# A fused transformer layer on eight cores: three adaLN weight units moved to the end of the weight stream and multiplied on TensorE

**Trace summary.** One profiled execution on the slowest core, in us unless ns is written; L12 is line 12 of the kernel. 1 busy time (PEld: TensorE's weight loads), 2 busy tenths in 40 slices (PEclk: granted clock), 3 DMA queues, 4 the chain that ended last, 5 costly groups with the idle time before them and its releaser, 6 DMA issues.

```text
span 852.3 us, 6799 instructions; the slowest of 8 cores (842.0 to 852.3 us)
## 1 busy us (share of the span) xinstructions
PE 692.4 (81%) x2516; PEld 424.2 (50%) x2516; DVE 567.0 (67%) x483; ACT 316.8 (37%) x335; POOL 5.0 (1%) x18
## 2 busy tenths in 40 slices
PE   7778977999999999897777768658658887778866
PEld 2533333369857785332455545345335544455443
DVE  3857765747567583517768876676676667677586
ACT  4241010131311120104274544444536556566475
POOL 1000000000000000000000000000000000000000
PEclk9768977688787999998698898789789999999998
DMA  9999999989999999999999999999999999999992
GB/s 277 345 340 347 333 340 346 342 241 342 340 345 343 328 347 341 344 329 346 343 345 330 350 342 348 328 343 341 342 343 340 340 344 338 339 343 340 341 303 91
DMA packets 40758, 281.04 MB, mean 330 GB/s; under 512 B 4563, under 2 KB 4691, under 8 KB 7126
## 3 DMA queue, kind: packets, MB, share of 16 engines
q1 hardware_dynamic: 40480, 279.82, 96.8%
q10 hardware_dynamic: 246, 0.79, 0.3%
HBM read 280.07 MB, written 0.52 MB: 329 GB/s over the span
## 4 chain that ended last, share of the span: by engine, by line
DMA 58%; PE 27%; DVE 6%; SPq 4%; ACT 3%; issue 1%; DVEq 0%; ACTq 0%
DMA raw<-w_dn 23%; DMA raw<-w_ada 18%; DMA raw<-w_up 13%; PE ps L1060 5%; DMA raw<-w_uk 4%; PE ps L1001 4%; PE ps L1024 3%; SPq L325 3%; DVE split L819 3%; PE ps L942 2%; ACT split L510 2%; PE ps L1113 2%; DVE acc L640 2%; PE ps L1114 2%; PE ps L964 2%; PE ps L1037 2%
## 5 line engine op out<-in xcount | busy, mean ns | idle before, releaser
L819 DVE TENSOR_TENSOR split<-raw,split 128x2048 fp32r<-128x2048 f32 x107 | 244.5, 2291 | 117.6 <-ACT split L510 117.4
L510 ACT ACTIVATE split<-raw 128x2048 fp32r<-128x2048 f32 x107 | 204.0, 1912 | 169.8 <-DMA raw<-w_up 106.1
L640 DVE SCALAR_TENSOR_TENSOR acc<-raw,csil,acc 128x1024 f32<-128x1024 f32 x176 | 225.9, 1283 | 55.1 <-DMA raw<-w_ada 47.8
L1113 PE MATMUL ps<-split,h_parts 128*128 128x512 f32 x192 | 93.2, 486 | 67.8 <-DVE split L819 64.8
L1113 PE MATMUL ps<-split,small 128*128 128x512 f32 x252 | 103.0, 409 | 38.5 <-DVE split L819 38.5
L1114 PE MATMUL ps<-split,small 128*128 128x512 f32 x252 | 98.6, 391 | 0.0
L1113 PEld LDWEIGHTS ps<-split,h_parts 128*128 128x128 f32 x192 | 44.4, 231 | 99.1 <-issue 65.7
L1114 PE MATMUL ps<-split,h_parts 128*128 128x512 f32 x192 | 88.1, 459 | 0.0
L1113 PEld LDWEIGHTS ps<-split,small 128*128 128x128 f32 x252 | 47.3, 188 | 64.1 <-issue 55.8
L942 PE MATMUL ps<-raw,feat 128*128 128x512 f32 x128 | 69.5, 693 | 0.0
L1131 PE MATMUL ps<-raw,feat 128*64 128x512 f32 x128 | 58.8, 603 | 0.0
(11 more groups left out here) (164 smaller groups left out, 567.9 us busy)
## 6 DMA issues: line engine op xcount, KB each, us to landing
raw<-w_ada SPq DMA_DIRECT2D x96, 1024.0 KB, 30.2
raw<-w_up SPq DMA_DIRECT2D x64, 1024.0 KB, 33.0
raw<-w_dn SPq DMA_DIRECT2D x60, 1024.0 KB, 33.7
raw<-w_wo SPq DMA_DIRECT2D x16, 1024.0 KB, 22.6
raw<-w_uq SPq DMA_DIRECT2D x6, 1024.0 KB, 21.8
feat<-xt SPq DMA_DIRECT2D x4, 1024.0 KB, 11.5
raw<-w_cq SPq DMA_DIRECT2D x4, 1024.0 KB, 32.5
raw<-w_ckv SPq DMA_DIRECT2D x4, 1024.0 KB, 33.2
```

Of the source, the lines that this page charges most:

```text
L510: A(parts_of(x)[0], src, ACT.Copy).then_inc(hi_done, 1)
L640: op_ = V.scalar_tensor_tensor(out=to, in0=src[:, k], scalar=csil[:, 0, row:row + 1], in1=to, op0=ALU.mult, op1=ALU.add)
L819: V.tensor_tensor(low, src, high.bitcast(F32), ALU.subtract).then_inc(lo_done, 1)
L1113: M(o, st, low[:, cols], start=first, stop=False)
```

**Starting point.**

| what | us |
|---|---|
| time, median of 3 runs | 850.8 (849.6 to 851.74) |
| the profiled execution's own time | 854.17 |
| its span on the slowest core (core 7) | 852.3 |
| spans of the 8 cores | 842.0 to 852.3 |
| PE busy, PEld busy | 692.4 (81%), 424.2 (50%) |
| DVE busy, ACT busy | 567.0 (67%), 316.8 (37%) |
| DMA | 281.04 MB, 330 GB/s over the span, queue of the weights 96.8% of 16 engines |
| chain that ended last | DMA 58%, PE 27%, DVE 6%, SPq 4%, ACT 3% |

**Reference program.**

```python
D_MODEL, SEQ, MLP_HIDDEN, EPS = 2048, 512, 8192, 1e-6

def rmsnorm(x, g):
    return x * rsqrt(mean(x * x, axis=-1) + EPS) * g

def squared_relu_mlp(h, w_up, w_down):
    return jnp.square(jax.nn.relu(h @ w_up)) @ w_down

def sublayer(x, c_act, w_ada, b_ada, g_pre, g_post, fn):
    shift, scale, gate = jnp.split(c_act @ w_ada + b_ada, 3, axis=-1)
    h = rmsnorm(x, g_pre) * (1 + scale[:, None, :]) + shift[:, None, :]
    return x + gate[:, None, :] * rmsnorm(fn(h), g_post)

c_act = jax.nn.silu(c)          # c is (1, 2048): one row for all tokens
x = sublayer(x, c_act, ada_w[i, 0], ..., mixer)    # latent attention
x = sublayer(x, c_act, ada_w[i, 1], ..., mlp)
```

**Patch.**

- The last three ada units (93, 94, 95: the last three of the eight that make the right half, columns 1024 to 2047, of the second gate) leave their places in the MLP and become the last three units of the stream, behind the last `dn` unit. VectorE's accumulation for that half stops after five units. It starts from a diagonal matrix of the bias, so that the sum over the partitions contains the bias.
- TensorE brings this half of the gate straight into one PSUM bank (`LATE_BANK`): a matmul with ones over `acc`, and then, for each of the three late units, four plain float32 matmuls of 128 x 512 blocks with a stationary operand `c_wide`, in which one silu column is repeated 64 times.
- The closing norm's matmul stands between the first and the second late unit on TensorE. The right half of the result is `normed * PSUM gate + residual` in two VectorE steps, where it was one.
- The `dn` units are no longer loaded in quarters; only the very last (ada) unit is loaded in two halves. The four pieces of splitting remain for the last `dn` unit alone.
- The one plain-float32 `dn` unit (59) is now split like the others.
- The folded layout of the result puts blocks 0 and 1 into the upper and lower partitions of the first column half, and 2 and 3 into the second.

```diff
--- before.py
+++ after.py
@@ -63,6 +63,7 @@
 
 RAW = 14
 SPLIT = 3
+LATE = 3
 
 PE_ADA = (2, 4)
 ADA_BEFORE = [u - sum(v < u for v in PE_ADA) for u in range(ADA_UNITS + 1)]
@@ -84,7 +85,9 @@
 
 def ada_after(kind, c):
 
-    return 2 if (kind, c) == STEPS[0] or kind == "dn" and c < 7 else 0
+    if (kind, c) == STEPS[0] or kind == "dn" and c < 5:
+        return 2
+    return 1 if (kind, c) == ("dn", 5) else 0
 
 
 def stream_order():
@@ -123,6 +126,7 @@
     for kind, c in STEPS:
         weights(kind, 4 * c, 4 * c + 4)
         fill(ada_after(kind, c))
+    fill(LATE)
     return order
 
 
@@ -132,7 +136,7 @@
 def is_split(x):
 
     kind, i = x
-    return kind == "up" and i % 4 != 2 or kind == "dn" and i != 4 * CHUNKS - 5
+    return kind == "up" and i % 4 != 2 or kind == "dn"
 
 
 ORDER = stream_order()
@@ -140,7 +144,8 @@
 NUMBER = {x: n for n, x in enumerate(x for x in ORDER if x[0] not in ("ada", "rope"))}
 SPLITS = [x for x in ORDER if is_split(x)]
 PART = {x: n for n, x in enumerate(SPLITS)}
-QUARTERED = SPLITS[-4:]
+EDGE = SPLITS[-1]
+HALVED = ORDER[-1]
 
 
 def trunk(nc, xt, x_own, pos, mask, params, kv_gain, units, out):
@@ -220,21 +225,23 @@
     sq_ring = acc[:, 1, :].rearrange("p (b t) -> p b t", b=2)
     blocks = [slice(n * 512, (n + 1) * 512) for n in range(4)]
 
-    res_2, gate_2 = (area[i][:, 0:1024] for i in (1, 3))
+    gate_2 = area[3][:, 0:1024]
+    c_wide = area[3][:, 1024:1024 + 2 * LATE * OWN].rearrange("p (r q) -> p r q", q=OWN)
     y_2, lower_2 = area[0][:, 1024:2048], area[2][:, 0:1024]
-    FOLDED = (0, 2, 1, 3)
+    res_2 = [area[1][:, 1024 * h:1024 * h + 512] for h in (0, 1)]
+    LATE_BANK = 2
 
     def rows_of(n):
 
-        return slice(0, OWN) if n < 2 else slice(OWN, P)
+        return slice(0, OWN) if n % 2 == 0 else slice(OWN, P)
 
     def other_rows_of(n):
 
-        return slice(OWN, P) if n < 2 else slice(0, OWN)
+        return slice(OWN, P) if n % 2 == 0 else slice(0, OWN)
 
     def folded(v, n):
 
-        return v[rows_of(n), blocks[n % 2]]
+        return v[rows_of(n), blocks[n // 2]]
 
     def parts_of(x):
 
@@ -248,7 +255,7 @@
     par_full, kv_full, pos_full, mask_full, own_full = (sem(n) for n in ("par_full", "kv_full", "pos_full", "mask_full", "own_full"))
     x_full = [sem(f"x_full{i}") for i in range(4)]
     raw_full = [sem(f"raw_full{s}") for s in range(RAW)]
-    piece_full = {(x, n): sem(f"piece_full{x[1]}_{n}") for x in QUARTERED for n in range(4)}
+    half_full = [sem(f"half_full{k}") for k in (0, 1)]
     piece_hi, piece_lo = sem("piece_hi"), sem("piece_lo")
     hi_done, lo_done, unit_used, rope_out = sem("hi_done"), sem("lo_done"), sem("unit_used"), sem("rope_out")
     consts, ones_done, dve_own = sem("consts"), sem("ones_done"), sem("dve_own")
@@ -270,7 +277,7 @@
         "r_sq", "r_sum", "r_sd", "xn2_done", "h2_ps", "h2_mod", "h2_hi", "h2_lo"))
     up_out, ut_ps, relu_done, sqr_done, hid_hi, hid_lo = (sem(n) for n in (
         "up_out", "ut_ps", "relu_done", "sqr_done", "hid_hi", "hid_lo"))
-    res_up, sq_fold = sem("res_up"), sem("sq_fold")
+    res_up, sq_fold, c_spread, late_ps = sem("res_up"), sem("sq_fold"), sem("c_spread"), sem("late_ps")
     out_done, out_put = sem("out_done"), sem("out_put")
 
     def filled(eng, x):
@@ -321,13 +328,14 @@
             if u >= RAW:
                 read(sp, ORDER[u - RAW])
             src = units[x[0]][x[1]]
-            if x not in QUARTERED:
+            if x != HALVED:
                 sp.dma_start(raw[:, u % RAW, 0:src.shape[1]], src).then_inc(raw_full[u % RAW], 16)
             else:
-                for n in FOLDED:
-                    sp.dma_start(raw[:, u % RAW, blocks[n]], src[:, blocks[n]]).then_inc(piece_full[x, n], 16)
-        for n in (0, 1):
-            sp.wait_ge(out_done, n + 1)
+                for k in (0, 1):
+                    half = slice(1024 * k, 1024 * k + 1024)
+                    sp.dma_start(raw[:, u % RAW, half], src[:, half]).then_inc(half_full[k], 16)
+        for n in (0, 2):
+            sp.wait_ge(out_done, n // 2 + 1)
             sp.dma_start(out[:, blocks[n]], folded(y_2, n)).then_inc(out_put, 16)
         sp.wait_ge(out_put, 16 * 4)
 
@@ -557,17 +565,17 @@
 
         def piece_hi_of(x, n):
 
-            act.wait_ge(piece_full[x, n], 16)
+            src = filled(act, x)
             used(act, SPLITS[PART[x] - SPLIT])
-            A(parts_of(x)[0][:, blocks[n]], raw[:, AT[x] % RAW, blocks[n]], ACT.Copy).then_inc(piece_hi, 1)
+            A(parts_of(x)[0][:, blocks[n]], src[:, blocks[n]], ACT.Copy).then_inc(piece_hi, 1)
 
         hidden_out(0)
         for step in STEPS[1:]:
             kind, c = step
             for i in range(4):
                 x = (kind, 4 * c + i)
-                if x in QUARTERED:
-                    for n in FOLDED:
+                if x == EDGE:
+                    for n in range(4):
                         piece_hi_of(x, n)
                 elif is_split(x):
                     hi(x)
@@ -578,11 +586,11 @@
             if kind == "dn" and 0 <= c + 1 - GATE2_ROWS < 4:
                 gate_rows(1, c + 1 - GATE2_ROWS)
             if kind == "dn" and 0 <= c + 3 - GATE2_ROWS < 2:
-                n = 2 + c + 3 - GATE2_ROWS
-                A(folded(res_2, n), res[:, blocks[n]], ACT.Copy).then_inc(res_up, 1)
-
-        for m, n in enumerate(FOLDED):
-            act.wait_ge(dn_ps, m + 1)
+                h = c + 3 - GATE2_ROWS
+                A(res_2[h][OWN:P], res[:, blocks[2 * h + 1]], ACT.Copy).then_inc(res_up, 1)
+
+        for n in range(4):
+            act.wait_ge(dn_ps, n + 1)
             A(folded(lower_2, n), ps[other_rows_of(n), 4 + n, :], ACT.Copy).then_inc(low_out, 1)
         for h in (0, 1):
             act.wait_ge(y_add, 2 * h + 2)
@@ -591,8 +599,8 @@
                 act.wait_ge(y_sq, 5)
         act.wait_ge(sq_fold, 1)
         A(stat[:, 37:38], ps[:, 0, 0:1], ACT.Sqrt, bias=eps_col, scale=1.0 / D).then_inc(y_sd, 1)
-        for n in (2, 3):
-            act.wait_ge(out_done, n - 1)
+        for n in (1, 3):
+            act.wait_ge(out_done, n // 2 + 1)
             act.dma_start(out[:, blocks[n]], folded(y_2, n)).then_inc(out_put, 16)
 
 
@@ -629,7 +637,12 @@
                 src = filled(dve, ("ada", u)).rearrange("p (k n) -> p k n", k=2)
                 for k in (0, 1):
                     row, to = 2 * i + k, acc[:, a % 2, :]
-                    if row == 0:
+                    if row == 0 and a == ACCS - 1:
+                        dve.wait_ge(col_ps, a - 1)
+                        link(V.tensor_tensor(tiled(to, 8), ident[:].unsqueeze(1).broadcast_to([P, 8, P]),
+                                             pcol[:, C_BIAS + 8 * a:C_BIAS + 8 * a + 8].unsqueeze(2).broadcast_to([P, 8, P]),
+                                             ALU.mult))
+                    if row == 0 and a < ACCS - 1:
                         if a == 1:
                             dve.wait_ge(sq_ps, KT)
                         if a >= 2:
@@ -847,44 +860,51 @@
 
         def piece_lo_of(x, n):
 
-            dve.wait_ge(piece_hi, 4 * QUARTERED.index(x) + FOLDED.index(n) + 1)
+            src = filled(dve, x)
+            dve.wait_ge(piece_hi, n + 1)
             high, low = (v[:, blocks[n]] for v in parts_of(x))
-            V.tensor_tensor(low, raw[:, AT[x] % RAW, blocks[n]], high.bitcast(F32), ALU.subtract).then_inc(piece_lo, 1)
+            V.tensor_tensor(low, src[:, blocks[n]], high.bitcast(F32), ALU.subtract).then_inc(piece_lo, 1)
 
         for step in STEPS[1:]:
             kind, c = step
             if step == ("up", GATE2_ROWS):
-                gate_columns(1, GATE2)
+                post = C_POST + KT
+                V.tensor_copy(gcol[:, 8:16], pcol[:, post + 8:post + 16])
+                link(V.tensor_tensor(gcol[:, 0:8], vec[:, GATE2:GATE2 + 8], pcol[:, post:post + 8], ALU.mult))
+                V.tensor_copy(c_wide, csil[:, 0, KT - 2 * LATE:KT].unsqueeze(2).broadcast_to([P, 2 * LATE, OWN])).then_inc(c_spread, 1)
             if kind == "up" and 0 <= c - GATE2_ROWS < 4:
                 diagonals(1, c - GATE2_ROWS)
             for i in range(4):
                 x = (kind, 4 * c + i)
-                if x in QUARTERED:
-                    for n in FOLDED:
+                if x == EDGE:
+                    for n in range(4):
                         piece_lo_of(x, n)
                 elif is_split(x):
                     lo(x)
                 if i == 1 and step in PARTS_IN:
                     hidden_lo(PARTS_IN[step])
-            if kind == "dn" and 0 <= c + 1 - GATE2_SUMS < 2:
-                columns(11 + c - GATE2_SUMS)
+            if kind == "dn" and c + 1 == GATE2_SUMS:
+                columns(10)
             ada(ada_after(*step))
 
 
-        for m, n in enumerate(FOLDED):
-            dve.wait_ge(low_out, m + 1)
+        for n in range(4):
+            dve.wait_ge(low_out, n + 1)
```

(68 more changed lines are left out.)

**Estimate beforehand.** The weight stream was taken as the bound, other engines only behind its last unit. Stream end 836 plus about 6 us gave 842 for the span of 852.3; shaded to 9 us off, the forecast was 842.0 us, range 838.5 to 846.5.

**Outcome.** Run time stayed within half a per cent, down by 0.37%.

| | before | changed |
|---|---|---|
| first session, median (20 runs each) | 851.2 | 848.27 |
| ratio | | 0.9963, interval 0.9949 to 0.9976 |
| later session (11 and 6 runs) | 854.48 | 849.75 |
| ratio | | 0.9942, interval 0.9927 to 0.9958 |
| mean of the 8 cores' spans, profiled execution | 847.1 | 843.7 |

The kernel is faster, by 3 us in the first session and by 5 in the second; 9 us were forecast, and 848.27 lies outside the range of 838.5 to 846.5. The single execution scatters (843.9 to 852.8 us): each of the 8 cores was the slowest in at least one of the 20 executions, and the times have a standard deviation of 2.3 us where the means of the 8 cores' spans have 1.0.

What follows compares the result with a forecast made beforehand.

Steps and rivals of the forecast that it cites:

- The kernel is bound by the stream, and only behind the last unit do other engines set the time.: Between 780 and 800 us the weight stream runs at DMA share 1.00, 341 GB/s; behind it the whole closing norm stands open.
- Quarters cost bandwidth; without them the last landing comes 3 us earlier.: From 810 us on: 7.8 MB at 341 GB/s would end near 833 us, stragglers near 836, instead of about 839.
- 13 us lie behind the last landing now.: Kernel before, its tail: last high pieces end at 841.1, normed result starts at 847.5, store ends at 852.3.
- From the last `dn` unit's landing to the reciprocal 9.0 us.: Closing norm in the changed kernel: four pieces of 0.65 and the same 6.4 us to the reciprocal take 9.0.
- The last `dn` unit lands 9.2 us ahead of the last unit.: End of the changed stream: three ada units of 3.1 us follow, so the norm is ready about when the stream ends.
- Behind the last half unit only two matmuls of 0.45 us remain.: TensorE's share of the about 6 us behind the last half unit: two float32 matmuls, 0.45 us each.
- Two steps of 1.5 and a store of 3.4.: The rest of the about 6 us behind the last half unit: two VectorE steps (1.5 us) and the store (3.4).
- The new order might lower the stream's rate by 1%.: Strongest way to end not faster: 341 to 337 GB/s loses 8.5 us, time near 851; chance of slower 0.03.
- the allowance of 1 us: Shading of the forecast sum for a closing norm that comes 1 us late; 9 us are taken off the time.

**Why the forecast had the direction right and two to three times the size.**

The change was forecast to save 9 us and saved 3 in the first session (848.3 after 851.2) and 5 in a later one (849.75 after 854.5). The main cause of the measured gain: the stream's last three units, the late ones, land while the closing norm runs, which hides 7.8 us (mean of the cores) between the last `dn` unit's landing and the last landing. With only their place undone, the kernel took 859.3 us against 853.9 for the kernel before, and 1.0056 of its time instead of 0.9942 to 0.9963. The main cause of its small size: two parts of the same change lengthen the way that is being hidden. Whole `dn` units make the way from the last `dn` unit's landing to the norm's reciprocal, its last step ahead of the result, 9.5 us instead of 6.7 (with the quarters put back it was 6.1 against 9.7, but the stream ended later and the kernel took 848.8 us against 849.8, a gain within the noise). And TensorE's fixed order puts two late units behind the norm's sum, so that their matmuls end 3.1 us after the reciprocal (1.4 with one of the two moved ahead of the sum). 11.5 + 2.8 + 3.1 - 7.8 makes the 9.6 us measured from the last landing to the end; 11.5 were there before. With 1.4 us from the stream's earlier end, the mean span of the profiled executions fell by 3.4 us. The 1.4 is the weakest term: the two profiled executions of the changed kernel differ by 3.1 us in their last landing (834.2 and 837.2), but only by 0.3 in the time behind it (9.6 and 9.3).

Point by point, each step of the forecast told in short:

- "The kernel is bound by the stream, and only behind the last unit do other engines set the time." Right. The changed kernel's queue moved 344 GB/s at a share of 1.00 between 780 and 800 us.
- "Quarters cost bandwidth; without them the last landing comes 3 us earlier." The mechanism was right, the size not, and its price was left out. The last landing came 1.4 us earlier (835.6 to 834.2). I took the whole difference between the mean rate and 341 GB/s as lost to the quarters; part of it was that some of the 16 parts of each transfer were ahead and had nothing left to move (the share was 0.80 between 830 and 836 us), and a unit counts from its last part. Nor did the quarters lower the rate all along: it was 242 GB/s for 4 us where they began and 341 for the next 5. And quarters let ScalarE and VectorE overlap on a unit. In the kernel before with all but the last `dn` unit whole, the last four units landed within 11.5 us instead of 12.5, but 14.6 us followed instead of 11.5, and the kernel became 0.4% slower. This term, forecast as a gain of 3 us, is a loss when it is done alone.
- "13 us lie behind the last landing now." The landing records say 11.9 on the core that was read and 11.5 as a mean; I had estimated the landing at 839 from a rate that faded out, where it was 840.4. That is 1.5 us of gain that wasn't there to be had.
- "From the last `dn` unit's landing to the reciprocal 9.0 us." Right in its sum: 9.5, of which one core's half-speed TensorE makes 0.2. Its parts were not: splitting the unit took 2.2 instead of 2.6, and the rest 7.3 instead of 6.4, as VectorE was still at the unit before it. That 9.5 is more than the 6.7 before was not noticed.
- "The last `dn` unit lands 9.2 us ahead of the last unit." 7.8: the last units landed 2.6 us apart instead of 3.1. That the parts that lag catch up at the end, when the others have nothing left to move, would explain it, but was not tested. So the norm ended 1.7 us behind the stream and was not hidden whole.
- "Behind the last half unit only two matmuls of 0.45 us remain." This is the step that failed most. The late matmuls ended 4.7 us behind the last landing instead of 0.9. I followed the data and not TensorE's program: one engine works in one order, and the norm's sum, which waits for the norm, stood ahead of eight of the twelve late matmuls. With the second unit's matmuls moved ahead of the sum, the time from the last landing to the end fell to 8.0 us, from 9.6 and 9.3 in two executions without that edit; 0.4 us of the 1.7 were given back by a later reciprocal. That two matmuls take 0.9 us was right by luck: in the row that the 0.45 was read from, the 8 instructions in 3.65 us were four matmuls, so one took 0.91. In the changed kernel two run side by side, so that a pair took about as long as one did before (1.94 us for the two pairs of a unit).
- "Two steps of 1.5 and a store of 3.4." Right: 1.5 and 3.2 on the slowest core.
- "The new order might lower the stream's rate by 1%." It didn't: 344 GB/s between 780 and 800 us, where it was 341.

In sum: 3.0 of landing became 1.4, the tail before was 11.5 and not 13, and the tail after 9.6 and not 6 (7 with the allowance of 1 us). Together that is 5.7 us, where 5.6 are missing between the 9 forecast and the 3.4 of the mean span. The Trainium skill says in "PSUM — Partial Sum Buffer", section "Engine vs sequencer instructions", that matmuls start and complete in program order; the trace agrees, with the 2.42 us for which VectorE waited on matmuls whose weights had landed at 835.5 and 838.0 us, and which began at 841.36.

What stays open: whether all late matmuls ahead of the sum, or quarters together with that order, would give more. The run with quarters had 6.3 us behind the last landing, but ended only 1 us earlier, with overlapping intervals. The later session shows a larger gain (0.9942) than the first (0.9963), and the kernel before itself took 851.2 us in the first and 853.9 and 854.5 in two later ones; no run here explains the difference.

**What to carry to other kernels.**

When work is moved under a wait, count the wait from the engine's own program as well: everything behind a blocked instruction on the same engine is blocked with it, even if its data is there. Before the pieces of a transfer are merged for bandwidth, add up the overlap between the engines that worked on them piece by piece (here 2.8 to 3.6 us lost for 1 to 2.7 us of stream). And take the landing of the last part from the trace's records instead of from a rate that fades out.

**What the runs showed of the hardware.**

The 16 parts of one transfer can land far apart: on the slowest core of the changed kernel the last half unit's parts came between 824.8 and 838.0 us, on one core of the run with one late unit more ahead of the norm's sum between 832.9 and 835.6. The Trainium skill, "DMA: Bandwidth & Descriptors", section "Why a DMA increments its semaphore by 16 and not by 1", says that a transfer runs on up to 16 engines that finish independently; the trace agrees, and shows for that last transfer a spread of 4.9 to 13.1 us over the cores of one execution of the changed kernel. The slow parts set each landing: on the slowest core the DMA share had fallen to 0.68 between 820 and 830 us, and five transfers were still to land, the last at 838.0.

TensorE fell to its lower clock (granted 0.50, 1.2 of 2.4 GHz) for the whole of the second last `dn` unit on the slowest core of the changed kernel, after waits of 1.07, 1.15 and 2.11 us between units; the matmuls then started 0.43 us apart instead of 0.23. The last `dn` unit ran at full clock again. The last two rows are stretches, in the columns used above (clock third from the end):

```profile
832.55 0.68 PE L1133 MATMUL ps<-split,small 128*128 128x512 f32 x1 [2.11 <-DVE split L832]
833.02 0.63 PE L1134 MATMUL ps<-split,small 128*128 128x512 f32 x1
...
836.74 0.39 PE L1134 MATMUL ps<-split,small 128*128 128x512 f32 x1
...
832.70:836.00 3.30, 3.30 (x8) 2.54 (x9) 2.11 (x4) 0.05 (x1) 0.00 (x0) 0.50 0.06 26
836.20:838.00 1.80, 1.80 (x10) 1.17 (x9) 0.67 (x1) 1.25 (x3) 0.00 (x0) 1.00 0.04 18
```

On this core it cost about 1.6 us: 7.5 us passed from the last `dn` unit's landing to its last matmul, and 5.9 on a core of another execution whose VectorE ended its split just as late. Core 1 had the same fall after a wait of 2.65 us, but ahead of the last `dn` unit's landing, where no loss was seen. With the late units ahead of the last chunk it happened on all 8 cores, in 8 to 13 matmuls each.

Two matmuls with 64 columns of stationary operand ran side by side when their results went to different halves of the PSUM partitions. In the kernel before, the plain float32 `dn` unit sends all four matmuls to partitions 0 to 63; in the changed kernel those of a late unit go to both halves in turn. Each of these matmuls stands as two instructions in the trace, a unit's four so as x8. The rows: line, instructions, shortest, median and longest duration in ns, first and last start:

```profile
L1161 PE MATMUL ps<-raw,feat x8: 592/592/643, 832.4 to 835.5; 128*64 128x512 f32 x8
...
L1222 PE MATMUL ps<-raw,feat x8: 592/592/643, 838.0 to 839.3; 128*64 128x512 f32 x8
```

The same eight instructions of the same length took 3.65 us before and 1.94 us in the changed kernel, at a granted clock of 1.00 in both; in the trace the two of a pair start within 0.01 us of each other, and the pairs 0.43 us apart. Without that, the two late units behind the norm's sum would have taken 7.3 us instead of 3.65 (an estimate from the first row).
